# Splitting the memory activations inside the sparse attention, in a hybrid block on eight cores

**Profile.** How to read it: one execution, slowest core, us unless ns; L and a number is a source line. 1 busy time by engine, 2 the same in 40 slices (tenths; PEclk the granted TensorE clock), 3 DMA queues, 4 the chain that set the end, 5 groups by cost and what they waited for, 6 DMA issues and landing times.

```text
span 661.8 us, 8296 instructions; the slowest of 8 cores (648.3 to 661.8 us)
## 1 busy us (share of the span) xinstructions
PE 611.2 (92%) x3167; PEld 515.7 (78%) x3167; DVE 522.0 (79%) x595; ACT 371.6 (56%) x523; POOL 101.6 (15%) x54
## 2 busy tenths in 40 slices
PE   6989999999999996669899999799989989999996
PEld 6989987888888885559679888687867767788885
DVE  3685779999999788986845564899797846899994
ACT  4775565342222376538645554758555534988882
POOL 2111276212110123231203101220000000000000
PEclk9989999999999996789979999989989998999999
DMA  8843662201110185575232330358999844999970
GB/s 241 272 138 89 204 209 79 78 32 37 60 33 33 35 265 178 189 231 156 91 96 96 98 126 2 127 169 272 297 308 333 272 174 153 306 340 322 326 288 32
DMA packets 31703, 112.28 MB, mean 170 GB/s; under 512 B 3760, under 2 KB 4144, under 8 KB 31664
## 3 DMA queue, kind: packets, MB, share of 16 engines
q1 hardware_dynamic: 31664, 111.76, 52.4%
HBM read 111.22 MB, written 0.52 MB: 169 GB/s over the span
## 4 chain that ended last, share of the span: by engine, by line
PE 72%; DVE 19%; issue 4%; ACT 3%; DMA 1%; SPq 0%; DVEq 0%; ACTq 0%
PE ps L579 21%; DVE wL L1517 8%; PE ps L604 6%; PE ps L758 6%; PE ps L759 6%; PE ps L760 6%; PE ps L918 4%; PE ps L834 2%; PE ps L836 2%; PE ps L624 2%; PE ps L835 2%; PE ps L626 2%; PE ps L625 2%; PE ps L1088 2%; PE ps L1090 2%
## 5 line engine op out<-in xcount | busy, mean ns | idle before, releaser
L1117 ACT ACTIVATE wH<-wraw 128x1024 fp32r<-128x1024 f32 x151 | 155.8, 1053 | 41.0 <-PE ps L579 26.0
L1517 DVE TENSOR_TENSOR wL<-wraw,wH 128x1024 fp32r<-128x1024 f32 x120 | 162.0, 1379 | 19.3 <-ACT wH L1117 16.7
L566 POOL TENSOR_TENSOR wL<-wraw,wH 128x1024 fp32r<-128x1024 f32 x31 | 77.0, 2489 | 254.9 <-ACT wH L1117 254.9
L579 PE MATMUL ps<-wH,a0H 128*128 128x512 f32 x128 | 57.1, 446 | 12.9 <-DVE wL L1517 10.4
L758 PE MATMUL ps<-uH,wH 128*128 128x512 f32 x160 | 64.1, 401 | 0.6 <-DVE sc L1632 0.6
L760 PE MATMUL ps<-uH,wL 128*128 128x512 f32 x160 | 63.1, 395 | 0.0
L759 PE MATMUL ps<-uL,wH 128*128 128x512 f32 x160 | 63.1, 395 | 0.0
L579 PE MATMUL ps<-wH,a1H 128*128 128x512 f32 (+1 forms) x144 | 56.5, 393 | 2.2 <-DVE a1L L1801 0.8
L1517 DVE TENSOR_TENSOR wL<-wffn,wH 128x1024 fp32r<-128x1024 f32 x45 | 52.8, 1222 | 5.5 <-ACT wH L1117 4.1
L579 PE MATMUL ps<-wL,a0H 128*128 128x512 f32 x128 | 55.6, 434 | 0.0
L579 PE MATMUL ps<-wH,a1L 128*128 128x512 f32 (+1 forms) x144 | 55.4, 385 | 0.0
(11 more groups left out here) (301 smaller groups left out, 1272.5 us busy)
## 6 DMA issues: line engine op xcount, KB each, us to landing
wraw<-in_wstream SPq DMA_DIRECT2D x151, 512.0 KB, 5.7
wffn<-in_wstream SPq DMA_DIRECT2D x45, 512.0 KB, 13.8
xin<-in_x_win SPq DMA_DIRECT2D x4, 512.0 KB, 9.4
wraw<-in_wstream SPq DMA_DIRECT2D x4, 344.0 KB, 10.4
kvt<-in_x_win SPq DMA_DIRECT2D x2, 512.0 KB, 9.2
sc<-in_x_win SPq DMA_DIRECT2D x2, 512.0 KB, 9.4
xv<-in_mem SPq DMA_DIRECT2D x2, 512.0 KB, 8.0
sc<-in_bar SPq DMA_DIRECT2D x1, 512.0 KB, 5.2
```

Of the source, the lines that this page charges most:

```text
L566: pool.tensor_tensor(lo, src, hi.bitcast(F32), ALU.subtract).then_inc(w_lo_p, 1)
L579: done = mm(*args, **kwargs)
L1117: act.activation(hi, src, ACT.Copy).then_inc(w_hi, 1)
L1517: dve.tensor_tensor(lo, src, hi.bitcast(F32), ALU.subtract).then_inc(w_lo_d, 1)
```

**Old kernel.**

| | us |
|---|---|
| time, median of 2 runs | 661.49 (660.45 to 662.53) |
| profiled execution, its time | 663.61 |
| profiled execution, span of the slowest core | 661.8 |
| spans of the 8 cores | 648.3 to 661.8 |
| TensorE busy | 611.2 (92%) |
| VectorE busy | 522.0 (79%) |
| ScalarE busy | 371.6 (56%) |
| GpSimd busy | 101.6 (15%) |
| the mH copies (ScalarE, L1393), start of the first | 424.2 |
| the mL subtractions (GpSimd, L537), start of the first | 425.4 |

**Reference program.**

```python
def reference(x, mem, ...):
    u = _rms(x, norm_mix[i])
    (dq, dckv, iq, ik, iw, sq, sk, sv, zz, xbc, dt, gates) = _split_cols(u @ w_in[i], IN_SPLITS)
    y_dsa = dsa_mixer(dq, dckv, iq, ik, iw, ...) @ w_br_dsa[i]      # top-k sparse attention, 16 heads
    y_swa = swa_mixer(sq, sk, sv, ...) @ w_br_swa[i]                # sliding window
    y_ssm = mamba2_mixer(zz, xbc, dt, ...) @ w_br_ssm[i]
    g = jax.nn.sigmoid(gates)
    merged = g[:, :, 0] * y_dsa + g[:, :, 1] * y_swa + g[:, :, 2] * y_ssm
    x = x + merged @ w_out[i]
    x = x + memory_cross_attention(_rms(x, norm_xa[i]), _rms(mem, norm_mem[i]), ...)
    x = x + swiglu_ffn(_rms(x, norm_ffn[i]), ...)

def memory_cross_attention(u, m, wq, wkv, ...):
    kv = (m @ wkv).reshape(b, m.shape[1], 2, XA_HEADS, XA_HEAD_DIM)   # m: the memory activations
    ...
```

**Patch.** mL gets an allocation of its own instead of lying over buffers of the attention, and mH lies over sqs, whose place is exchanged with that of dqs. The room comes from `dynamic_dma_scratch_size=1024`. ScalarE copies mH[0] in round 2 and mH[1] in round 4 of the sparse attention, after the rounding of that round; GpSimd's two subtractions stand ahead of the first chunk of gate5 instead of the first chunk of dsa1.

```diff
@@ allocation
+        mL = sb("mL", [P, MT, KT, P], F32R)
...
-        dqs, sqs = sb("dqs", [P, PAIRS, 2, P], F32R, g2), sb("sqs", [P, PAIRS, 2, P], F32R, g2)
+        sqs, dqs = sb("sqs", [P, PAIRS, 2, P], F32R, g2), sb("dqs", [P, PAIRS, 2, P], F32R, g2)
...
-        mH, mL = sb("mH", [P, MT, KT, P], F32R, g2), sb("mL", [P, MT, KT, P], F32R, g2)
+        mH = sb("mH", [P, MT, KT, P], F32R, g2)
+        sb("past_dqs", [P, D], F32, g2)
+        sb("past_dqs2", [P, D], F32, g2)
@@ GpSimd
-                       tiles["swa0"][0]: own_x, tiles["dsa0"][0]: own_skip, tiles["dsa1"][0]: memory_rest}
+                       tiles["swa0"][0]: own_x, tiles["dsa0"][0]: own_skip, tiles["gate5"][0]: memory_rest}
@@ ScalarE, the rounds of the sparse attention
                 round_chunks(min(c_sparse + u + N_SPLIT, c_sparse + len(in_sparse) + N_SPLIT - 1))
+                if u in (2, 4):
+
+                    m = u // 2 - 1
+                    act.wait_ge(b_s, PAIRS)
+                    act.wait_ge(m_g, MT)
+                    act.activation(flat(mH[:, m, :, :]), mem_g[:, m, :], ACT.Copy).then_inc(m_hi, 1)
...
             round_past("dsa0", 2)
-            for m in range(MT):
-                act.activation(flat(mH[:, m, :, :]), mem_g[:, m, :], ACT.Copy).then_inc(m_hi, 1)
-
             read_out(act, "gate0", "gate5", "z1")
@@ program
-    nc = bacc.Bacc("TRN2", target_bir_lowering=False, num_devices=CORES)
+    nc = bacc.Bacc("TRN2", target_bir_lowering=False, num_devices=CORES, dynamic_dma_scratch_size=1024)
```

**Forecast.** TensorE was taken to set the pace during the sparse attention, so any stop there is paid in full. The terms, 661.5 + 8.2 + 3 − 3, gave 669.7 us; the forecast was 669.5 us, between 664 and 676.

**Outcome.** Slower: a run takes 0.82% more time than it did.

| | before | after |
|---|---|---|
| median of the runs, us | 662.52 (10 runs) | 666.25 (11 runs) |
| ratio, 95% interval | | 1.0082 (1.0062 to 1.0103) |
| profiled execution, its time, us | 663.61 | 668.09 |
| spans of the 8 cores, us | 648.3 to 661.8 | 656.8 to 666.3 |

The kernel became slower by 0.8%, 5.4 us of 661.5 (between 4.1 and 6.8 by the interval). The two subtractions and the two copies are the same instructions as before; what changed is which work stands behind them.

A forecast was written before the change was run, and what follows sets the result against it.

The forecast's parts named there:

- The pause of TensorE: Round 4 of the sparse attention: TensorE stands about 8.2 us for the low part of gate5's first weight chunk.
- The clock: Behind the 8 us pause TensorE also loses its granted clock, as after an earlier stretch with waits: +3 us.
- The return behind the sparse attention: At 424 us, copies and subtractions taken off: about 2.2 us of VectorE waits back, perhaps 0.8 of clock: −3 us.
- The addresses and the descriptor scratch: New buffer addresses and smaller descriptor scratch: counted as nothing, since the page shows no GpSimd descriptor in the queues.
- The case against the forecast: 425 to 440 us gives back some 6 us of wait and clock; later rounds hide part of the pause: then 661.

**Why the prediction came out as it did.**

The main cause is the order of GpSimd's queue. Its subtraction for the low part of gate5's first weight chunk (chunk 66) began 27 us before TensorE needed it and ended 24.5 us before; the change put in front of it the two subtractions that make mL, of which the second waits for a ScalarE copy in round 4 of the sparse attention. TensorE waited 8.0 us for that chunk, on all eight cores. With these two subtractions moved behind GpSimd's parts of gate5's and swa0's first chunks (66 and 69), and nothing else changed, the wait was gone, the sparse attention took 90.4 us instead of 99.9 (90.5 before the change), and the lowest time was 656.4 us, against 665.7 for the kernel with the change. With the order kept and both copies in round 2, TensorE waited 2.1 us: so some 6 of the 8.0 us are the wait for the late second copy, and 2 the two subtractions themselves.

Point by point (a stage is measured between starts of TensorE's products; mem0 to mem3 are the products with the memory activations, and the three stages together go from the first score product to the last of mem3):

- The pause of TensorE was put at 8.2 us, as a chain of rounding, copy, subtraction and low part behind the turn of round 4; it measured 7.97. Here the mechanism and the size held.
- The clock was put at +3 us, from one stretch of 6.3 us at 0.50 in the trace before. With TensorE kept busy through the pause by 32 products nobody needs, the clock stayed at 1.00 and the sparse attention got 1.2 to 2.6 us shorter on cores at full clock up to there (2.3 by the medians of all). So the term exists and was put somewhat high: on some cores the 1.2 GHz stretch lasted about 3 us behind the pause, on others over 5.
- The return behind the sparse attention was put at −3 us, mostly a wait of TensorE for VectorE. From the last decay product (the end of the sparse attention) to the last of mem3 the cores went from 117.3 us (116.5 to 118.6) to 114.9 (113.4 to 115.1), 2.4 by the medians and 3.1 by the lowest. The size held, and with only the addresses and the scratch changed it did not come (117.4 us). The way to it is only in part shown: the two low parts of VectorE went from 4.92 to 2.35 us, but TensorE's wait for the first of them only from 3.3 to 2.9.
- The addresses and the descriptor scratch were counted as nothing. With them alone the three stages took 209.4 us (206.8 to 212.1), against 208.3 (206.7 to 211.8): held.
- What the sum left out: making chunk 66's low part later also takes it away from beside VectorE. An addition of 16 elements, 2.37 us beside it, took 0.17, and TensorE's wait of 1.7 us behind it in round 0 was gone; with the subtractions moved behind chunk 69 the long addition was back on every core and the wait on those at full clock there. That is a missing term of 0 to −1.7, by whether a core has its full clock there.

With what was measured, the sum is 8.0 for the wait, 1.2 to 2.6 for the clock, 0 to −1.7 for the addition and −2.4 to −3.1 for the return: between 4.4 and 8.2 us, against 8.2 forecast and 4.1 to 6.8 measured. The forecast of 669.5 us was 3 us above the 666.25 measured. The clock's size and the missing term pull that way, but by amounts that differ from core to core, so that this range is too wide to show that they are the whole of it. The stages by the cores' medians say +6.6 us, more than the ratio's 5.4. A likely reason is that the time goes by the slowest core: core 1, the slowest in the profile before, was granted 0.76 between 336 and 350 us where the seven others had 0.94 to 1.00, so that it had lost some 3 us already. No run tests this.

The case against the forecast was that the stretch behind the sparse attention gives back some 6 us and later rounds hide part of the pause. Neither came: 2.4 us came back, and on core 2, at full clock in both traces up to the pause, the sparse attention grew from 90.5 to 98.1 us, which is the wait of 8.0 and some 1.3 of clock, less the 1.7 of the addition: nothing of the pause was hidden.

**What to carry to other kernels.**

Before work is moved to an idle engine, read what stands behind the new place in that engine's queue, when it is needed, and what the moved work waits for. Idle share says nothing of it: GpSimd was idle 85% of the span and still held TensorE for 8.0 us. The same work placed behind the two chunks that are needed early fell into a stretch where GpSimd was idle, brought the time from the first score product to the last product with the memory activations from 208.3 us to 205.2, and left the sparse attention at 90.4 us.

**What the runs showed of the hardware.**

- A half-clock stretch costs nothing where a wait follows that it fits into: in the kernel before, four cores lost about 1.6 us where the others waited 1.7. Two of them took 90.1 and 90.4 us for the sparse attention, against 90.4 to 90.5 on three that waited; the other two, with 91.4 and 91.5, had a second stretch at half clock (0.53 from 334 to 336 us on core 0, 0.50 on core 6).
- A VectorE instruction of 16 elements and two inputs that starts behind a GpSimd subtraction of 128x1024 lasts until that ends: 2.37 us instead of 0.17. The profile books the difference as VectorE's busy time and not as a wait.
- The 1.2 GHz stretch behind one and the same pause of 8.0 us lasts from about 3 to over 5 us, depending on the core. With 32 products of 0.23 us in the pause it does not come at all.
